# Partial sums of prompt attention: added and gated on GpSimd in place of products with a 0/1 matrix

## The edit

The `fold` items leave the lists of TensorE and VectorE and enter GpSimd's. ScalarE drains a head in two activations of 64 rows, which bring the high-V and low-V rows to the same 64 partitions, the ones that the head has in the result. GpSimd then adds these two, adds the two halves of columns, and multiplies by the gate. `fold` no longer takes a bank of the ring (4, 5, 7). On GpSimd the order at the end is fold.10, w0 (the low half of the first branch weight), fold.11. The 0/1 table is no longer loaded.

```diff
-    item = {s: m for m, s in enumerate(x for x in STEPS if x[0] in ("keys", "values", "turn", "fold", "norm"))}
+    item = {s: m for m, s in enumerate(x for x in STEPS if x[0] in ("keys", "values", "turn", "norm"))}
...
+    both_halves = sb("t_sum", [P, 2 * P], F32, A["cq"])
...
+    def heads_of(u):
+        return [unit(u, x)[:3] for x in ((0, 2) if u % PER == 1 else (0,))]
+    def folded(u):
+        return sum(len(heads_of(x)) for x in range(u + 1))
...
             elif s[0] == "w0":
                 g.wait_ge(S["mergeh"], 1)
+                g.wait_ge(S["fold"], folded(NU - 2))
                 g.tensor_tensor(E["w0_lo"][:], E["w"][0][:], E["w0_hi"][:].bitcast(F32), ALU.subtract).then_inc(S["mergel"], 1)
+            elif s[0] == "fold":
+                u = s[1]
+                if u == 0:
+                    g.wait_ge(S["ones"], 1)
+                    g.wait_ge(tab, 32)
+                if u == NU - 1:
+                    g.wait_ge(S["mergel"], 1)
+                g.wait_ge(S["out"], u + 1)
+                for n, (a, e, q) in enumerate(heads_of(u), folded(u - 1)):
+                    r, c = own_rows(e), slice(q * P, (q + 1) * P)
+                    if n > 0:
+                        g.wait_ge(S["fold"], n)
+                    g.tensor_tensor(both_halves[r], o2[r, u % 2, 0], o2[r, u % 2, 1], ALU.add).then_inc(S["half"], 1)
+                    g.wait_ge(S["half"], n + 1)
+                    g.tensor_tensor(both_halves[r, 0:P], both_halves[r, 0:P], both_halves[r, P:2 * P], ALU.add).then_inc(S["whole"], 1)
+                    g.wait_ge(S["whole"], n + 1)
+                    g.tensor_tensor(aof[r, a, c], both_halves[r, 0:P], gm[r, a, c], ALU.mult).then_inc(S["fold"], 1)
...
                 a_.wait_ge(S["value"], NB * (u + 1))
                 if u > 1:
-                    a_.wait_ge(S["fold"], u - 1)
-                n = 2 if u % PER == 1 else 1
-                copy(o2[:, u % 2, 0:n], bk[:, VALUES, 0:n * 2 * P].rearrange("p (e x) -> p e x", e=n), "out")
+                    a_.wait_ge(S["fold"], folded(u - 2))
+                for n, (a, e, q) in enumerate(heads_of(u)):
+                    for x in range(2):
+                        i = a_.activation(o2[own_rows(e), u % 2, x], bk[own_rows(x), VALUES, n * 2 * P:(n + 1) * 2 * P], ACT.Copy)
+                i.then_inc(S["out"], 1)
...
-            elif kind == "fold":
-                v.wait_ge(S["fold"], u + 1)
-                for n, x in enumerate((0, 2) if u % PER == 1 else (0,)):
-                    a, e, q, _ = unit(u, x)
-                    r, c = own_rows(e), slice(q * P, (q + 1) * P)
-                    i = v.tensor_tensor(aof[r, a, c], bk[r, bank(s), n * P:(n + 1) * P], gm[r, a, c], ALU.mult)
-                i.then_inc(S["drained"], 1)
...
-                v.wait_ge(S["drained"], item["fold", PER * (u + 1) - 1, 0] + 1)
+                v.wait_ge(S["fold"], folded(PER * (u + 1) - 1))
...
-            elif kind == "fold":
-                free(t, s)
-                t.wait_ge(S["out"], u + 1)
-                if u == 0:
-                    t.wait_ge(S["ones"], 1)
-                for n in range(2 if u % PER == 1 else 1):
-                    for x in range(2):
-                        i = t.matmul(bk[:, bank(s), n * P:(n + 1) * P], fold[:], o2[:, u % 2, n, x * P:(x + 1) * P], start=x == 0, stop=x == 1)
-                i.then_inc(S["fold"], 1)
             elif kind == "norm":
                 free(t, s)
                 t.wait_ge(S["dg"], u + 1)
+                t.wait_ge(S["ones"], 1)
...
 # TensorE's and VectorE's lists lose 3:fold.0.0 to 3:fold.11.0; GpSimd's gains them:
-... 3:zero.0.0 3:ones.0.0 3:ct.3.0 3:clear.0.0 3:w0.0.0 4:blank.0 ...
+... 3:zero.0.0 3:ones.0.0 3:ct.3.0 3:fold.0.0 ... 3:fold.9.0 3:clear.0.0 3:fold.10.0 3:w0.0.0 3:fold.11.0 4:blank.0 ...
```

More of the change, by code:

```diff
@@ L1778, in attend @@
     prob = sb("t_prob", [P, 2, NB, BLK])
-    hide, fold, ones = sb("t_hide", [P, NB // 2, BLK], F32, A["gain"]), sb("t_fold", [P, P], F32, A["cq"]), sb("t_ones", [P, P], F32, A["sg"])
+    hide, ones = sb("t_hide", [P, NB // 2, BLK], F32, A["gain"]), sb("t_ones", [P, P], F32, A["sg"])
     gm, aof = (sb("t_" + x, [P, NPAIR, OWN], F32, A["arena"] + 4 * i * NPAIR * OWN) for i, x in enumerate(("gm", "aof")))
@@ L1784, in attend @@
     o2 = sb("t_o", [P, 2, 2, 2 * P], F32, A["s0"] + 8 * RH * RD)
+    both_halves = sb("t_sum", [P, 2 * P], F32, A["cq"])
     NONE = (QD, ROPE)
     bk = E["bank"]
-    names = ("zero nil ones up_l keys kh score sa nm exp turn pth drained vals vh value out fold tot rinv dg norm aoh mergeh mergel cleared cth ctp ctv").split()
+    names = ("zero nil ones up_l keys kh score sa nm exp turn pth drained vals vh value out half whole fold tot rinv dg norm aoh mergeh mergel cleared cth ctp ctv").split()
     S = {x: sem("t_" + x) for x in names}
@@ L1824, in _ @@
                         sp.dma_start(kk[e][x][r:r + ROPE].bitcast(F32), T["PT"][x]).then_inc(pe_in, 16)
-        for to, src in ((hide[:], T["hide"]), (fold[:], T["fold"]), (gm[:], T["GM"][:, :, 0:OWN].rearrange("a p t -> p a t"))):
+        for to, src in ((hide[:], T["hide"]), (gm[:], T["GM"][:, :, 0:OWN].rearrange("a p t -> p a t"))):
             sp.dma_start(to, src).then_inc(tab, 16)
@@ L1954, in _ @@
                 if both or b >= NB // 2:
-                    v.wait_ge(tab, 48)
+                    v.wait_ge(tab, 32)
                     v.tensor_tensor_reduce(bk[:, b], bk[:, b], hide[:, b % 2], 1.0, -3e38, ALU.add, ALU.max, mx[:, u % 2, b:b + 1]).then_inc(S["sa"], 1)
@@ L2072, in _ @@
                 t.wait_ge(S["dg"], u + 1)
+                t.wait_ge(S["ones"], 1)
                 t.matmul(bk[:, bank(s)], ones[:], dg[:].rearrange("p n q -> p (n q)"), start=True, stop=True).then_inc(S["norm"], 1)
-    stage.taken, stage.S, stage.turns, stage.splits, stage.folds, stage.clears = taken, S, NB * NU, len(item) + 1, NU, len(clear_runs(second.taken))
+    stage.taken, stage.S, stage.turns, stage.splits, stage.folds, stage.clears = taken, S, NB * NU, len(item) + 1, folded(NU - 1), len(clear_runs(second.taken))
     stage.steps = STEPS
@@ L2452 @@
 3:turn.0.1 3:score.1.2 3:turn.0.2 3:score.1.3 3:score.2.0 3:turn.0.3 3:score.2.1 3:value.0.1 3:turn.1.0 3:turn.1.1 3:value.0.2 3:score.2.2 3:value.0.3
-3:turn.1.2 3:turn.1.3 3:fold.0.0 3:score.2.3 3:keys.1.0 3:value.1.0 3:keys.1.1 3:value.1.1 3:turn.2.0 3:score.3.0 3:keys.1.2 3:value.1.2 3:keys.1.3 3:score.3.1
-3:score.3.2 3:value.1.3 3:turn.2.1 3:turn.2.2 3:score.3.3 3:turn.2.3 3:value.2.0 3:fold.1.0 3:value.2.1 3:score.4.0 3:score.4.1 3:turn.3.0 3:turn.3.1
-3:score.4.2 3:value.2.2 3:value.2.3 3:turn.3.2 3:turn.3.3 3:value.3.0 3:score.4.3 3:value.3.1 3:fold.2.0 3:turn.4.0 3:value.3.2 3:score.5.0 3:value.3.3
@@ L2456 @@
-3:turn.4.1 3:norm.0.0 3:turn.4.2 3:score.5.1 3:score.5.2 3:score.5.3 3:turn.4.3 3:fold.3.0 3:value.4.0 3:keys.2.0 3:value.4.1 3:keys.2.1 3:turn.5.0 3:value.4.2
-3:value.4.3 3:keys.2.2 3:keys.2.3 3:turn.5.1 3:score.6.0 3:score.6.1 3:value.5.0 3:turn.5.2 3:turn.5.3 3:score.6.2 3:score.6.3 3:fold.4.0 3:values.1.0
+3:turn.1.2 3:turn.1.3 3:score.2.3 3:keys.1.0 3:value.1.0 3:keys.1.1 3:value.1.1 3:turn.2.0 3:score.3.0 3:keys.1.2 3:value.1.2 3:keys.1.3 3:score.3.1
+3:score.3.2 3:value.1.3 3:turn.2.1 3:turn.2.2 3:score.3.3 3:turn.2.3 3:value.2.0 3:value.2.1 3:score.4.0 3:score.4.1 3:turn.3.0 3:turn.3.1
@@ L2458 @@
+3:score.4.2 3:value.2.2 3:value.2.3 3:turn.3.2 3:turn.3.3 3:value.3.0 3:score.4.3 3:value.3.1 3:turn.4.0 3:value.3.2 3:score.5.0 3:value.3.3
+3:turn.4.1 3:norm.0.0 3:turn.4.2 3:score.5.1 3:score.5.2 3:score.5.3 3:turn.4.3 3:value.4.0 3:keys.2.0 3:value.4.1 3:keys.2.1 3:turn.5.0 3:value.4.2
+3:value.4.3 3:keys.2.2 3:keys.2.3 3:turn.5.1 3:score.6.0 3:score.6.1 3:value.5.0 3:turn.5.2 3:turn.5.3 3:score.6.2 3:score.6.3 3:values.1.0
 3:value.5.1 3:values.1.1 3:turn.6.0 3:value.5.2 3:score.7.0 3:values.1.2 3:values.1.3 3:turn.6.1 3:score.7.1 3:value.5.3 3:values.1.4 3:score.7.2 3:score.7.3
-3:values.1.5 3:value.6.0 3:turn.6.2 3:values.1.6 3:values.1.7 3:value.6.1 3:score.8.0 3:turn.6.3 3:score.8.1 3:value.6.2 3:fold.5.0 3:value.6.3 3:turn.7.0
@@ L2460 @@
-3:norm.1.0 3:turn.7.1 3:score.8.2 3:turn.7.2 3:turn.7.3 3:score.8.3 3:keys.3.0 3:fold.6.0 3:keys.3.1 3:value.7.0 3:turn.8.0 3:keys.3.2 3:score.9.0 3:keys.3.3
-3:score.9.1 3:score.9.2 3:value.7.1 3:value.7.2 3:turn.8.1 3:value.7.3 3:score.9.3 3:turn.8.2 3:turn.8.3 3:value.8.0 3:fold.7.0 3:value.8.1 3:value.8.2
+3:values.1.5 3:value.6.0 3:turn.6.2 3:values.1.6 3:values.1.7 3:value.6.1 3:score.8.0 3:turn.6.3 3:score.8.1 3:value.6.2 3:value.6.3 3:turn.7.0
+3:norm.1.0 3:turn.7.1 3:score.8.2 3:turn.7.2 3:turn.7.3 3:score.8.3 3:keys.3.0 3:keys.3.1 3:value.7.0 3:turn.8.0 3:keys.3.2 3:score.9.0 3:keys.3.3
@@ L2462 @@
+3:score.9.1 3:score.9.2 3:value.7.1 3:value.7.2 3:turn.8.1 3:value.7.3 3:score.9.3 3:turn.8.2 3:turn.8.3 3:value.8.0 3:value.8.1 3:value.8.2
```

(24 more changed lines are left out.)

## The program it belongs to

```python
def attend(args):                      # one block of 128 queries, 8 heads
    qblk, start = args
    s = jnp.einsum('bqhd,bkhd->bhqk', qblk, k).astype(jnp.float32) * scale
    qpos = start + jnp.arange(qb_len, dtype=jnp.int32)
    s = jnp.where(kpos[None, :] <= qpos[:, None], s, -jnp.inf)
    p = jax.nn.softmax(s, axis=-1).astype(v.dtype)
    return jnp.einsum('bhqk,bkhv->bqhv', p, v)
...
mla_o = mla_mixer(q_nope, q_pe, c_kv, k_pe, w_uk, w_uv) * jax.nn.silu(g_m)
p_mla = mla_o @ w_br_mla
```

## Where the time went without the edit

| | us |
|---|---|
| three runs | 684.57, 686.0, 703.68 |
| the profiled execution | 684.61 |
| its span on the slowest core | 682.7 (eight cores: 675.9 to 682.7) |
| prompt attention, first fold to last | 507.4 to 617.4 |

### Profiler output for the unedited kernel

One profiled execution on the slowest core, in us unless ns is written; L12 is line 12 of the kernel. 1 busy time (PEld: TensorE's weight loads), 2 busy tenths in 40 slices (PEclk: granted clock), 3 DMA queues, 4 the chain that ended last, 5 costly groups with the idle time before them and its releaser, 6 DMA issues. The chain is left out here.

```text
span 682.7 us, 10691 instructions; the slowest of 8 cores (675.9 to 682.7 us)
## 1 busy us (share of the span) xinstructions
PE 633.8 (93%) x3923; PEld 552.1 (81%) x3923; DVE 416.2 (61%) x833; ACT 313.5 (46%) x624; POOL 106.6 (16%) x152
## 2 busy tenths in 40 slices
PE   3899999999999999999979999997899999998995
PEld 2787788999998898887669987896788898887863
DVE  4644555567445443224565878776579787886944
ACT  3722444334314322112234457773378656686622
POOL 0123222220121210222212425011100000000000
PEclk9999999999999999999969999998999999999998
DMA  8873434423445320152633376228200000596001
GB/s 253 259 233 80 110 81 129 138 69 102 135 141 145 91 64 24 34 157 61 188 83 102 108 195 201 61 73 207 52 0 1 1 1 1 172 316 226 3 0 64
DMA packets 38772, 74.46 MB, mean 109 GB/s; under 512 B 7440, under 2 KB 23200, under 8 KB 38080
## 3 DMA queue, kind: packets, MB, share of 16 engines
q1 hardware_dynamic: 38000, 69.06, 35.4%
q0 software_dynamic: 720, 4.72, 2.1%
HBM read 65.99 MB, written 7.78 MB: 108 GB/s over the span
## 5 line engine op out<-in xcount | busy, mean ns | idle before, releaser
L133 PE MATMUL bank<-f_w,f_xt 128*128 128x512 f32 (+1 forms) x336 | 123.3, 367 | 13.9 <-DVE f_w L704 13.9
L135 PE MATMUL bank<-f_w,f_xt 128*128 128x512 f32 (+1 forms) x336 | 121.5, 362 | 0.0
L134 PE MATMUL bank<-f_w,f_xt 128*128 128x512 f32 (+1 forms) x336 | 121.4, 361 | 0.0
L133 PEld LDWEIGHTS bank<-f_w,f_xt 128*128 128x128 f32 x336 | 63.8, 190 | 23.7 <-issue 10.5
L135 PEld LDWEIGHTS bank<-f_w,f_xt 128*128 128x128 f32 x336 | 63.7, 190 | 9.4
L134 PEld LDWEIGHTS bank<-f_w,f_xt 128*128 128x128 f32 x336 | 63.8, 190 | 8.5
L599 ACT ACTIVATE m_kw_hi<-f_kr 128x512 fp32r<-128x512 f32 (+2 forms) x20 | 11.0, 566 | 93.7 <-POOL f_kr L498 74.4
L756 DVE TENSOR_TENSOR m_kw_lo<-f_kr,m_kw_hi 128x512 fp32r<-128x512 f32 (+1 forms) x16 | 11.1, 692 | 55.1 <-ACT m_kw_hi L599 55.1
L133 PE MATMUL bank<-e_xo,e_gw_hi 128*128 128x264 f32 x128 | 38.6, 302 | 1.4 <-DVE e_gw_lo L1340 1.4
L1927 DVE TENSOR_TENSOR t_pt<-bank,t_pt 128x512 fp32r<-128x512 f32 x48 | 32.2, 687 | 8.4 <-ACT t_pt L1877 7.6
L134 PE MATMUL bank<-e_xo,e_gw_hi 128*128 128x264 f32 x128 | 37.3, 292 | 0.0
(11 more groups left out here) (428 smaller groups left out, 1766.0 us busy)
## 6 DMA issues: line engine op xcount, KB each, us to landing
f_raw<-in_w_in SPq DMA_DIRECT2D x23, 512.0 KB, 6.6
e_gw_raw<-in_w_in SPq DMA_DIRECT2D x16, 512.0 KB, 4.7
f_rows<-in_x_all SPq DMA_DIRECT2D x14, 512.0 KB, 6.3
f_x<-in_x_turned SPq DMA_DIRECT2D x13, 512.0 KB, 4.8
e_w<-in_w_branch SPq DMA_DIRECT2D x8, 512.0 KB, 7.4
e_wo<-in_w_out SPq DMA_DIRECT2D x1, 4096.0 KB, 20.9
between_ZG<-d_zg SPq DMA_DIRECT2D x16, 132.0 KB, 1.9
e_z<-between_ZG SPq DMA_DIRECT2D x2, 1056.0 KB, 11.4
```

Source lines behind the costliest of these rows:

```text
L133: pe.matmul(out, lh, rh, start=start, stop=False)
L134: pe.matmul(out, lh, rl, start=False, stop=False)
L135: return pe.matmul(out, ll, rh, start=False, stop=stop)
```

## Timing with the edit

New time over old: 1.0039, so close to no change.

Over 20 runs each, the changed kernel took 687.16 us (median) against 684.76 us. The ratio is 1.0039, 95% interval 1.0022 to 1.0056: 2.7 us slower, between 1.5 and 3.8. A gain of 4.6 us was forecast. Some executions of either kernel ran in a slower state of the chip; the ratio leaves them out, the medians count them. The profiled execution took 685.6 us, its slowest core spanned 683.8 us.

The account below looks back on a forecast made before the run. The prediction took TensorE to bound the kernel where the change acts. Its terms, -6.8 for removed passes, +1 for drains and +1.2 for the tail, summed to -4.6 us: 681.5 us, between 677.5 and 687.5.

Parts of the forecast that it names:

- TensorE bounds the stage, so 52 passes taken off it save 6.8 us: From 490 to 580 us TensorE is busy 89.3 of 90 us; removing 52 passes outside the tail saves 6.8 us.
- Of ScalarE's longer drains 1 us is exposed: ScalarE empties the value bank in 32 half-height pieces, 12.5 us against 5.5 us; 1 us of it is exposed.
- GpSimd's sums run in idle time: GpSimd gets three operations per head, 26 us in all, and does them in idle time.
- The tail costs 1.2 us: Unit 10's longer drain and GpSimd's chain after it start the first branch product's second half about 1.2 us later.
- The way to the other side: Longer drains hold up turns on ScalarE and GpSimd slows VectorE, giving 689 us; no separate chance stated.

## Looking back

### Why the prediction was wrong

The main cause of the loss is the tail of prompt attention, and no gain earlier in the stage paid for it. GpSimd does the last two units' sums behind one another and around a weight split that TensorE also needs, and the first product that needs the last heads begins 2.5 us later than before (13.9 us after the last exp's start in place of 11.4), on all cores. Of that, 0.8 us comes from ScalarE's longer drain and the rest from GpSimd. With the last two units alone put back on TensorE, and all the others left on GpSimd, the tail had its old length and the kernel took 1.0010 (0.9994 to 1.0026) of the time before, against 1.0039 (1.0022 to 1.0056) with the change. The gain was missing because the stage before the tail kept its length: 114.3 us from the first to the last exp before the change, 114.5 after. The products taken off TensorE were worth 2.2 us in it and ScalarE's longer drains took 2.3 back. With whole drains and GpSimd's work kept, the kernel took 0.9999 (0.9977 to 1.0021) of the time before: the longer drains, in the stage and in the tail, are about as large as the loss, though in that run GpSimd's first addition was also 0.13 us shorter for each head.

- *TensorE bounds the stage, so 52 passes taken off it save 6.8 us.* This step failed. Without the passes and with nothing in their place the stage from the first to the last exp still took 112.2 us, so all of the TensorE work removed there, about 6.5 us, was worth 2.2 us. The argument was that TensorE was busy for 89.3 of 90 us. But matmul entries overlap, each lasting 0.27 us where a new one starts every 0.13, so a short stall can hide beneath one. In the stage before the change the matmul rows filled 98.6% of the time (112.7 of 114.3 us) and the weight loads 85% (97.7 us). The Trainium skill, "Perfetto Trace Analysis", section "Identifying the Most-Contended Engine", says that the busy share of the matmul rows is a poor measure of how close TensorE is to its limit, and that the rate of useful work and the busy share of the weight loads are to be used in its place. The trace agrees: the matmul rows promised 6.8 us and a third came. With the passes gone it was VectorE, with a fifth of its time free, that held the stage: cutting its 48 turn splits to half width took 2.8 us off (112.2 to 109.4), and halving ScalarE's copies as well 1.1 more. What that would give with the passes in place was not measured.
- *Of ScalarE's longer drains 1 us is exposed.* The mechanism was right and the size too small. They take 12.1 us in place of 5.5. With whole copies put back and GpSimd's work kept, the stage shrank by 2.3 us, as much as the removed products had been worth (2.2). The 1 us is the term that was too small.
- *GpSimd's sums run in idle time.* No run contradicts it for the stage: it is 112.2 us long with GpSimd's operations and whole drains, and 112.2 without either the operations or the products. The first of these runs had 3.4 us less of VectorE's work in the stage, so a small cost of GpSimd could be hidden. In the tail the step does not hold.
- *The tail costs 1.2 us.* The chain was right, the size too small: 2.5 us. The two heads of unit 10 took 4.2 us on GpSimd where 3.5 were forecast, since two of their operations took 0.93 and 0.79 us in place of 0.73 and 0.45. The rest was mostly the way from the last gating to the product. It takes 2.6 us in both traces, with a 1.2 us weight split of VectorE between the normalisation and the last low half. The forecast gave no term for it; its start of the product leaves about 2.0 us, worked back through its own terms.
- *Not foreseen: the low clock.* After the longer waits TensorE ran the first branch products at 1.2 GHz on all cores, 0.42 us an entry in place of 0.28. With the waits filled by idle products the low clock was gone and the output's products began 1.2 us sooner on the median core, but the kernel took 1.0043 (1.0023 to 1.0064) of the time before. That it costs time at the end is not shown.
- *The way to the other side, 689 us by all of ScalarE's 7 us and slower VectorE operations.* The time did end on that side. A part of the mechanism was there, 2.3 us in the stage and 0.8 in the tail by the longer drains, but not the slower VectorE operations: in the tail GpSimd's slowed, and the 2.33 us operation of VectorE went back to 0.70.

The sum read -6.8 + 1 + 1.2 = -4.6 us. Measured, it is -2.2 + 2.3 + 2.5 = +2.6 us, beside 2.7 us by the times. That they agree so closely is partly luck: the sum holds nothing for the low clock, while the output's products begin 3.9 us later than before on the median core, counted from the first exp, and the times' interval is 1.5 to 3.8 us. The measured 687.2 us also lies inside the stated range of 677.5 to 687.5, near its upper end; the range was laid around a start of 686.0 us, and twenty runs put the kernel before at 684.8.

### What to carry to other kernels

An engine whose rows show 99% busy may give back far less than the work taken off it, here a third: leave the disputed work out in one run, and see what the stage loses, before paying to move it elsewhere. Price the extra work of the engine that feeds the new place as well; here it cost all of the gain. Work moved to a slow, idle engine showed no cost in the middle of the stage and a cost at its end; there, add up the whole chain to the next stage's first product, other engines' unrelated items in it included. Keeping the last units where they were took the loss away here, and made no gain.

### What the runs showed of the hardware

- A copy from the accumulator banks on ScalarE costs by its columns, not by its rows: 64x256 took 0.379 us and 128x256 took 0.390, so cutting by rows doubled it.
- GpSimd and VectorE slow each other, and in these traces the one that began first kept its time. Before the change VectorE's 0.69 us operation of line 1990 began at 613.68, while GpSimd ran the 2.37 us weight split from 613.09, and took 2.33 us (2.32 to 2.34 on the eight cores). After it the same operation at 612.99, and one of 0.42 us at 612.13, kept their times, and the GpSimd operations that began behind them at 613.22 and 612.21 took 0.79 in place of 0.45 us and 0.93 in place of 0.73. All these VectorE operations read two operands from SBUF. The Trainium skill, "GPSIMD Engine Reference", section "Key points", names just these as contending, "DVE instructions in a 2-port perf mode or with two SBUF inputs"; the traces agree for the second kind.
- TensorE fell to 1.2 GHz after waits of 1.22, 0.79 and 2.28 us with work between them, and stayed at 2.4 GHz where the last of them, and the 1.35 us that followed, were filled to 0.29 and 0.64. In the kernel before, waits of 1.57 and 1.48 us left it at 2.4 GHz.
